# The cache-page gathers of the joint stage issued by GpSimd's queue instead of SyncE's

**Trace summary.** One profiled execution on the slowest core, in us unless ns is written; L12 is line 12 of the kernel. 1 busy time (PEld: TensorE's weight loads), 2 busy tenths in 40 slices (PEclk: granted clock), 3 DMA queues, 4 the chain that ended last, 5 costly groups with the idle time before them and its releaser, 6 DMA issues. The chain is left out here.

```text
span 2453.2 us, 41076 instructions
## 1 busy us (share of the span) xinstructions
PE 2342.7 (95%) x14418; PEld 2078.6 (85%) x14418; DVE 1451.9 (59%) x2583; ACT 1088.2 (44%) x2287; POOL 637.7 (26%) x532
## 2 busy tenths in 40 slices
PE   6999999999999999999979999799999998999998
PEld 6999988788777887878868988698999997789897
DVE  4446544466534665346638999588888885343342
ACT  3234432234322344123427877378888884111111
POOL 0023412143201342013414766541000021323222
PEclk9999999999999999999989999799999999999999
DMA  6677866788677796567746445244444323665651
GB/s 202 201 201 216 228 194 211 216 221 245 192 233 211 207 257 198 174 185 191 206 146 213 145 149 163 66 125 113 105 105 107 95 64 98 191 170 155 173 179 53
DMA packets 487694, 417.14 MB, mean 170 GB/s; under 512 B 56129, under 2 KB 438850, under 8 KB 480322
## 3 DMA queue, kind: packets, MB, share of 16 engines
q1 hardware_dynamic: 294354, 305.70, 43.1%
q10 hardware_dynamic: 191408, 102.51, 15.8%
q0 software_dynamic: 1728, 6.29, 0.8%
HBM read 307.65 MB, written 144.49 MB: 184 GB/s over the span
## 5 line engine op out<-in xcount | busy, mean ns | idle before, releaser
L65 PE MATMUL a_bank<-a_h_hi,a_w_hi 128*128 128x512 f32 (+1 forms) x1640 | 590.5, 360 | 6.5 <-DVE a_h_lo L842 5.0
L67 PE MATMUL a_bank<-a_h_hi,a_w_lo 128*128 128x512 f32 (+1 forms) x1640 | 579.2, 353 | 0.0
L66 PE MATMUL a_bank<-a_h_lo,a_w_hi 128*128 128x512 f32 (+1 forms) x1640 | 578.6, 353 | 0.0
L65 PEld LDWEIGHTS a_bank<-a_h_hi,a_w_hi 128*128 128x128 f32 x1640 | 309.1, 188 | 46.9 <-issue 8.5
L67 PEld LDWEIGHTS a_bank<-a_h_hi,a_w_lo 128*128 128x128 f32 x1640 | 308.7, 188 | 40.3
L66 PEld LDWEIGHTS a_bank<-a_h_lo,a_w_hi 128*128 128x128 f32 x1640 | 309.4, 189 | 35.1
L620 ACT ACTIVATE a_w_hi<-a_w_raw 128x1024 fp32r<-128x1024 f32 x168 | 174.8, 1040 | 317.6 <-PE a_bank L67 297.9
L849 DVE TENSOR_TENSOR a_w_lo<-a_w_raw,a_w_hi 128x1024 fp32r<-128x1024 f32 x164 | 225.8, 1377 | 81.3 <-ACT a_w_hi L620 81.1
L1982 DVE TENSOR_TENSOR t_pt<-t_bank,t_pt 128x512 fp32r<-128x512 f32 (+3 forms) x320 | 188.7, 606 | 31.9 <-ACT t_pt L1920 28.2
L1934 ACT ACTIVATE t_prob<-t_bank,t_nm 128x512 f32<-128x512 f32 (+3 forms) x320 | 195.6, 623 | 16.6 <-DVE t_nm L2002 14.4
L1920 ACT ACTIVATE t_pt<-t_bank 128x512 fp32r<-128x512 f32 (+3 forms) x320 | 162.6, 538 | 33.2 <-PE t_bank L2079 27.6
(11 more groups left out here) (380 smaller groups left out, 5401.3 us busy)
## 6 DMA issues: line engine op xcount, KB each, us to landing
a_w_raw<-in_w_in ACTq DMA_DIRECT2D x162, 512.0 KB, 4.9
between_zT<-a_zo SPq DMA_DIRECT2D x164, 256.0 KB, 2.6
between_LAT<-in_lat_pool SPq DMA_DIRECT2D x256, 128.0 KB, 2.9
p_lat<-between_LAT SPq DMA_DIRECT2D x64, 512.0 KB, 3.2
y_mg<-between_zT SPq DMA_DIRECT2D x112, 128.0 KB, 2.4
a_x<-in_x_prompt SPq DMA_DIRECT2D x16, 512.0 KB, 6.4
m_zt<-between_zT SPq DMA_DIRECT2D x16, 512.0 KB, 4.8
m_zs<-between_zT SPq DMA_DIRECT2D x32, 256.0 KB, 6.1
```

The lines of the kernel that those rows point to most:

```text
L65: pe.matmul(out, lh, rh, start=start, stop=False)
L66: pe.matmul(out, lh, rl, start=False, stop=False)
L67: return pe.matmul(out, ll, rh, start=False, stop=stop)
```

**Old kernel.**

- time before, median of 3 runs: 2458.32 us (2454.21 to 2458.72)
- the profiled execution's own time: 2455.03 us, span 2453.2 us
- busy: TensorE, VectorE, ScalarE, GpSimd: 2342.7 us (95%), 1451.9 (59%), 1088.2 (44%), 637.7 (26%)
- mean granted TensorE clock: 0.982 of full speed
- SyncE's queue (q1), ScalarE's (q10), GpSimd's (q0): 305.70 MB, 102.51 MB, 6.29 MB

**Task.**

```python
def decoder_layer(x, pos, lw, ret_mixer, mla_mixer):
    h = rms_norm(x, norm_g)
    z = h @ w_in                                     # 1024 -> 5280 columns
    q_r, k_r, v_r, g_r, c_q, c_kv, k_pe, g_m, mg_r, mg_m = jnp.split(z, ...)
    ...                                              # rope, retention with decay, head norm, silu gate
    q = (rms_norm(c_q, q_norm_g) @ w_uq).reshape(B, S, MLA_HEADS, MLA_NOPE + MLA_ROPE)
    c_kv = rms_norm(c_kv, kv_norm_g)
    mla_o = mla_mixer(q_nope, q_pe, c_kv, k_pe, w_uk, w_uv) * jax.nn.silu(g_m)
    merged = jax.nn.sigmoid(mg_r) * p_ret + jax.nn.sigmoid(mg_m) * (mla_o @ w_br_mla)
    y = x + merged @ w_out
    return y, c_kv, k_pe, ret_state

past_lat = cache_kv_latent[l, page_table].reshape(dec_b, past_len, KV_LORA)    # 256 pages of 128 rows x 256
past_pe = cache_k_rope[l, page_table].reshape(dec_b, past_len, MLA_ROPE)       # 256 pages of 128 rows x 32
```

**Change tried.**

`gather` moves, with its wait for the page table and its read of the page number, from SyncE's program to GpSimd's, at the same slots and after the same slot's tile work. The final wait for all pages stays with SyncE. ScalarE's weight loads are as before.

```diff
--- before.py
+++ after.py
@@ -344,16 +344,6 @@
 
                 for k in range(3):
                     stored(sp, NC * (0 if e == SAMPLE else prompt(e) // PER) + c - 1 - k)
-
-            def gather(i):
-
-                if i == 0:
-                    sp.wait_ge(tabled, 16)
-                b, k = divmod(i, N_PAGES)
-                page = sp.value_load(table[0:1, i:i + 1])
-                rows = slice(k * PAGE, (k + 1) * PAGE)
-                sp.dma_start(T["LAT"][b, rows], T["lat_pool"][ds(page, 1)].rearrange("a p c -> (a p) c")).then_inc(gathered, 16)
-                sp.dma_start(T["PEK"][b, rows], T["pe_pool"][ds(page, 1)].rearrange("a p c -> (a p) c")).then_inc(gathered, 16)
 
             def load_state(j):
                 h, u = divmod(j, 2)
@@ -466,8 +456,6 @@
                         sp.wait_ge(p_lo, k)
                     sp.dma_start(piece_raw(k), PIECES[k][2]).then_inc(p_in, 16)
                 each_tile(g, tile)
-                if 0 <= g - 8 < DEC_B * N_PAGES:
-                    gather(g - 8)
                 if g == LQ + 6:
                     done(sp, "rota", LQ_TILE - 1)
                     sp.dma_start(ukt_raw, T["w_ukt"]).then_inc(lq_in, 16)
@@ -582,12 +570,24 @@
                 for out, src, by in ((vm_hi, v_hi, vm_h), (vm_lo, v_lo, vm_l)):
                     g_.tensor_tensor(out, bc(src[0:NS, h:h + 1].bitcast(F32), NS, 4, RD), rows, ALU.mult).then_inc(by, 1)
 
+            def gather(i):
+
+                if i == 0:
+                    g_.wait_ge(tabled, 16)
+                b, k = divmod(i, N_PAGES)
+                page = g_.value_load(table[0:1, i:i + 1])
+                rows = slice(k * PAGE, (k + 1) * PAGE)
+                g_.dma_start(T["LAT"][b, rows], T["lat_pool"][ds(page, 1)].rearrange("a p c -> (a p) c")).then_inc(gathered, 16)
+                g_.dma_start(T["PEK"][b, rows], T["pe_pool"][ds(page, 1)].rearrange("a p c -> (a p) c")).then_inc(gathered, 16)
+
             power(0)
             for g in range(LAST):
                 s = norm_slot(g, 3)
                 if s is not None:
                     power(s)
                 each_tile(g, tile)
+                if 0 <= g - 8 < DEC_B * N_PAGES:
+                    gather(g - 8)
                 if g == LQ + 8:
                     done(g_, "o", LQ_TILE - 1)
                     for x in (v_hi, v_lo):
```

**After the run.** The edit cost 0.66% of the run time.

| | before | after |
|---|---|---|
| median of 4 runs each | 2458.52 us (2454.21 to 2459.07) | 2473.76 us (2470.53 to 2475.47) |
| ratio | | 1.0066, 95% interval 1.0054 to 1.0078 |
| profiled execution, time and span | 2455.03, 2453.2 us | 2474.99, 2473.3 us |

The account below looks back on a forecast made before the run. The prediction took TensorE to bound the joint stage, busy 347.28 of 360 us; minus 4 for returned waits and plus 6 for stalls and bursts made about 2 us slower, 2459 us, between 2447 and 2480.

Parts of the forecast that it names:

- TensorE is the bound, nothing reads a page in this stage.: Joint stage: TensorE busy 347.28 of 360 us at full clock, no gathered page read, so the change can save little.
- m_kp, the last load ahead of m_csq, comes earlier, and 2 to 6 us of TensorE's 9.3 us of waiting behind m_csq return.: Joint stage, GpSimd's m_csq: z loads no longer queue behind pages, so 2 to 6 us of TensorE's 9.3 return.
- An issue takes 577 ns; with the reads of the page numbers some 350 us, most of which fit into GpSimd's waits.: GpSimd's program: 512 issues, about 295 us, perhaps 350 with page-number reads; most fit waits of 301 and 119.3 us.
- The rival that they cost far more: GpSimd's issues cost far more than 577 ns; 17 tiles lose 1.5 us each, giving 2484 us; no separate chance given.
- Bursts beside the weight loads, 0 to 4 us.: Where GpSimd waits long ahead of a tile, unpaced gathers go out in bursts beside weight loads, costing 0 to 4 us.
- 0 to 0.5 us of stall for each tile, from the pairs ahead of m_cg_lo and m_rstd.: Tile's chain: one pair, about 1.3 us, ahead of each operation; 0 to 0.5 us of stall for each of 17 tiles.

**Why the prediction was near and yet on the wrong side of the noise.**

The prediction said 2459 us, about 2 us slower and inside the noise, in a range of 2447 to 2480. The kernel took 2473.76 us against 2458.52, 0.66% slower (0.54 to 0.78%). That is inside the range, but because the range was wide: the sum was some 13 us short.

**The main cause.** Gathers in GpSimd's program hold up the weights of TensorE, which is the bound of the stage, in two ways, and the clock adds to both: with both taken away the loss fell from 0.66% to 0.19%. TensorE needs each weight tile in a high half, made by ScalarE, and a low half, split off by VectorE.

1. *Bursts.* SyncE issued its gathers behind stores that wait for evictions, which spread them to one pair per 3.78 us. GpSimd has no such waits and issues 29 pairs in 42 us at the start, and again bursts where it idles between tiles. At the start a weight load then lands 9.7 us after its issue, and TensorE stands for 1.83 us. With SyncE's waits given to GpSimd this stall was gone; with whole bursts but pages of a sixteenth it was gone too, so the bytes make the load late, not the issues. The pacing took the loss from 0.66% to 0.37%. With the second cause removed, the kernel with bursts lost 0.48% and the paced one 0.19%. That is 0.29 points by the ratios in either pair, 7 us; by the medians it is 0.15 points in the first pair and 0.35 in the second, 4 to 9 us.
2. *GpSimd against VectorE.* In each tile GpSimd makes m_zt, m_csq, m_qk_lo and m_cg_lo, in this order, and two pairs of gathers, about 1 us each, stand between the first two. Behind them, in three tiles, m_csq begins just ahead of VectorE's split of the weights, which then takes up to 4.17 us instead of 1.2, through m_csq and m_qk_lo; in two of the three TensorE waits 2 us for it. All kernels that had the two pairs there showed these three long splits, and none of the others did. With the two pairs moved ahead of m_zt the two waits were 0.49 and 0.46 us and the loss fell from 0.66% to 0.48%; with the whole chain of a paced kernel cleared it fell from 0.37% to 0.19%. That is 0.18 points by the ratios, 4 us; by the medians 0.11 and 0.31 points, 3 to 8 us. The first of these runs prices the cause too low, because the moved pairs delayed another tile by some 3 us. With pages cut to a sixteenth, issues from GpSimd still cost 8.1 us more than from SyncE, so traffic isn't all of it. Why VectorE loses here is open: in the kernel before, a split began as close behind m_csq once, and VectorE got in after m_csq (1.84 us).

The intervals of the single ratios are 0.12 to 0.20 points to either side, so the sizes are rough, and the second step alone is hardly clear of them; that each mechanism is there rests on the waits that vanish with it. That the two pairs of runs give the same difference says only that the two causes add up, not that either size is sure. Both together are clear of the noise, from 0.66% to 0.19%. The remaining 0.19% (0.06 to 0.33%) stays open: with both causes taken away, TensorE's listed waits are within a microsecond of the kernel before.

Step by step:

- *TensorE is the bound, nothing reads a page in this stage.* Right, and the whole loss lies there: the next stage begins 20.2 us later in a span that is 20.1 us longer.
- *m_kp, the last load ahead of m_csq, comes earlier, and 2 to 6 us of TensorE's 9.3 us of waiting behind m_csq return.* Wrong. m_csq's waits for m_kp did fall, from 11.4 to 4.7 us, but the gathers took that time ahead of m_csq in GpSimd's program: VectorE waits for m_csq as before, 25.7 us against 25.6, and TensorE 10.1 against 9.3. A wait that ends earlier on one side only helps if the other side's program has nothing new in front.
- *An issue takes 577 ns; with the reads of the page numbers some 350 us, most of which fit into GpSimd's waits.* The size was right: 488 ns, 257 us in all and 77 us between the issues. The rival that they cost far more didn't come. What failed is the step from "fits into idle time" to "costs nothing": what the pairs moved was where GpSimd's arithmetic stands against VectorE's.
- *Bursts beside the weight loads, 0 to 4 us.* The right mechanism, undersized: the two stalls that follow bursts, 1.83 and 1.12 us, are together in that range, but pacing returned 4 to 9 us.
- *0 to 0.5 us of stall for each tile, from the pairs ahead of m_cg_lo and m_rstd.* A size near the mark by the wrong path, which is luck: the pairs that hurt are those ahead of m_csq, at two tiles, and by holding VectorE off the weights, not by a late tile.
- *The clock* was in no term of the sum. The granted clock fell from 0.982 to 0.977, by an estimate about 12.7 us of the profiled 20.1, and in the stretch of the start-up stall it stood at 0.86 where it had been at full speed. A microsecond of TensorE stall was priced as one microsecond. The profiled pair lost 20.1 us with 8.6 us more of listed waits; by the medians it is 15.2 us. Part of that is chance, since falls also followed waits that both kernels have, and the kernel before was itself granted 0.977 to 0.983 in other runs.

**What to carry to other kernels.**

Moving DMA issues to an idle engine also moves them to that engine's waits: look at what paced the old queue (here stores that wait for evictions), and give the new one the same waits, or a copy that nobody is in a hurry for goes out in a burst beside loads that are on time by a few microseconds. Then look at which arithmetic of the new engine comes behind the issues: here a shift of 2 us put two operations of GpSimd in front of VectorE's, which waited both out (4.14 us for 1.2). Moving the issues to another place in the program needs the same look: three pairs put ahead of m_zt made one tile 3 us late. Where TensorE is busy 96% of a stage, price a stall with the clock that it may cost behind it.

**What the runs showed of the hardware that was not expected.**

- One VectorE operation waited through two GpSimd operations on end (0.84 and 2.38 us): 4.14 us for a split of 1.2, at three tiles of the changed kernel, and at three tiles each with the gathers paced (up to 4.15) and with pages cut to a sixteenth (up to 4.17). In the kernel before, VectorE once got in after the first of the two (1.84 us), and again with SyncE copying pages cut to a sixteenth (1.40).
- A DMA issue of GpSimd took 488 ns, that of SyncE 492 or 502 (medians of the two lines), and the latent pages landed in 3.3 us instead of 2.9 (medians): by itself GpSimd's queue wasn't slow.
- Waits of 2 to 3 us of TensorE were followed by a lower granted clock in one execution and not in another: behind a 2.86 us wait at 929 us the clock stayed at full speed before the change, and behind one of 3.00 us at 945 us after it, it stood at 0.66 from 943 to 953 us.
